# A two-layer hybrid backbone on one core: work reordered at the seams between stages

**Profile.** One profiled execution on the slowest core, in us unless ns is written; L12 is line 12 of the kernel. 1 busy time (PEld: TensorE's weight loads), 2 busy tenths in 40 slices (PEclk: granted clock), 3 DMA queues, 4 the chain that ended last, 5 costly groups with the idle time before them and its releaser, 6 DMA issues. The chain is left out here.

```text
span 2794.5 us, 34830 instructions
## 1 busy us (share of the span) xinstructions
PE 2596.4 (93%) x13281; PEld 2113.9 (76%) x13281; DVE 1478.9 (53%) x1709; ACT 1297.9 (46%) x1677; POOL 772.3 (28%) x346
## 2 busy tenths in 40 slices
PE   6998999999999799998988998896899999999997
PEld 3775888888778688886756786675788888888885
DVE  2576331523523333303566324434788888888886
ACT  2571433232443322213544334254577767767765
POOL 0330443244223344443335545433100000000000
PEclk9999999999999899998989999998899999999998
DMA  7365232123113233322364433322799999999997
GB/s 232 106 212 181 91 91 83 53 91 91 46 61 106 68 98 91 105 91 74 108 214 141 119 93 124 95 90 103 275 375 349 330 365 353 343 340 368 351 324 279
DMA packets 234569, 496.53 MB, mean 178 GB/s; under 512 B 14864, under 2 KB 111408, under 8 KB 234288
## 3 DMA queue, kind: packets, MB, share of 16 engines
q1 hardware_dynamic: 232544, 494.20, 51.9%
q10 hardware_dynamic: 1872, 0.26, 0.1%
HBM read 493.37 MB, written 1.05 MB: 177 GB/s over the span
## 5 line engine op out<-in xcount | busy, mean ns | idle before, releaser
L291 POOL TENSOR_TENSOR unit_lo<-raw_units,unit_hi 128x1024 fp32r<-128x1024 f32 x244 | 596.7, 2467 | 1040.3 <-ACT unit_hi L283 1040.3
L2871 DVE TENSOR_TENSOR moe_unit_lo<-moe_raw,moe_unit_hi 128x2048 fp32r<-128x2048 f32 (+1 forms) x283 | 612.0, 2175 | 102.7 <-ACT moe_unit_hi L2865 99.8
L2865 ACT ACTIVATE moe_unit_hi<-moe_raw 128x2048 fp32r<-128x2048 f32 (+1 forms) x280 | 509.1, 1821 | 218.1 <-PE bank L311 217.2
L283 ACT ACTIVATE unit_hi<-raw_units 128x1024 fp32r<-128x1024 f32 x246 | 246.5, 1052 | 428.3 <-PE bank L311 427.4
L309 PE MATMUL bank<-unit_hi,hT_hi 128*128 128x256 f32 (+1 forms) x1168 | 418.4, 358 | 23.5 <-issue 13.3
L311 PE MATMUL bank<-unit_hi,hT_lo 128*128 128x256 f32 (+1 forms) x1168 | 397.4, 340 | 0.0
L310 PE MATMUL bank<-unit_lo,hT_hi 128*128 128x256 f32 (+1 forms) x1168 | 397.4, 340 | 0.0
L309 PE MATMUL bank<-moe_unit_hi,xe_T_hi 128*128 128x512 f32 (+1 forms) x768 | 290.2, 378 | 1.1 <-DVE xe_T_lo L2902 1.1
L310 PE MATMUL bank<-moe_unit_lo,xe_T_hi 128*128 128x512 f32 (+1 forms) x768 | 286.6, 373 | 0.0
L311 PE MATMUL bank<-moe_unit_hi,xe_T_lo 128*128 128x512 f32 (+1 forms) x768 | 286.0, 372 | 0.0
L309 PEld LDWEIGHTS bank<-unit_hi,hT_hi 128*128 128x128 f32 x1168 | 224.1, 192 | 70.0 <-issue 39.2
(11 more groups left out here) (403 smaller groups left out, 4214.4 us busy)
## 6 DMA issues: line engine op xcount, KB each, us to landing
moe_raw<-in_moe_w SPq DMA_DIRECT2D x224, 1024.0 KB, 7.3
raw_units<-in_w_in SPq DMA_DIRECT2D x160, 512.0 KB, 3.7
moe_raw<-in_moe_w SPq DMA_DIRECT2D x64, 768.0 KB, 4.3
ada_unit<-in_ada_w SPq DMA_DIRECT2D x40, 1024.0 KB, 5.2
raw_units<-in_ffn_w SPq DMA_DIRECT2D x66, 512.0 KB, 3.8
raw_units<-in_w_branch SPq DMA_DIRECT2D x48, 512.0 KB, 3.6
ada_first<-in_ada_w SPq DMA_DIRECT2D x8, 1024.0 KB, 13.9
raw_units<-in_w_out SPq DMA_DIRECT2D x16, 512.0 KB, 3.6
```

The source lines that it names most:

```text
L283: act.activation(half_of(view(whi, g), half), half_of(view(raw, g), half), ACT.Copy).then_inc(hi_ready, 1)
L291: eng.tensor_tensor(lo, whole, hi.bitcast(F32), ALU.subtract).then_inc(lo_ready, 1)
L2865: act.activation(moe_hi[:, at_unit % RING, 0:n], moe_raw[:, at_unit % SLOTS, 0:n], ACT.Copy).then_inc(hi_m, 1)
L2871: dve.tensor_tensor(moe_lo[:, at_unit % SLOTS, 0:n], moe_raw[:, at_unit % SLOTS, 0:n], moe_hi[:, at_unit % RING, 0:n].bitcast(F32), ALU.su ...
```

**Starting point.**

- median of the runs: 2798.11 us
- profiled execution: 2795.84 us, span 2794.5 us
- mean granted clock of TensorE: 0.972
- PE busy: 2596.4 us (93%)
- DVE busy: 1478.9 us (53%)
- ACT busy: 1297.9 us (46%)
- POOL busy: 772.3 us (28%)
- moved from memory: 493.37 MB, 177 GB/s over the span
- `unit_lo` on POOL, 128x1024: 244 times, mean 2467 ns
- `unit_hi` on ACT, 128x1024: 246 times, mean 1052 ns
- matmul of 512 columns with `unit_hi`: about 0.39 us each, one started every 0.23 us at full clock

**Task.**

```python
def mixer_sublayer(...):
    hc = rms_norm(xc, n_pre) * (1 + mods_c[1]) + mods_c[0]
    hx = rms_norm(x, n_pre) * (1 + mods_x[1]) + mods_x[0]
    proj = jnp.concatenate([hc, hx], axis=1) @ w_in
    ...
    ret_c, ret_x = retention_branch(...)
    ssd_c, ssd_x = ssd_branch(...)
    att_c, att_x = window_attention_branch(...)
    y = merge_branches([ret, ssd, att], gate_logits, w_branch, w_out)
    return ..., x + mods_x[2] * rms_norm(y, n_post)

def merge_branches(outs, gate_logits, w_branch, w_out):
    br = jnp.einsum('btnw,nwd->btnd', jnp.stack(outs, axis=2), w_branch)
    g = jax.nn.sigmoid(gate_logits).reshape(..., N_BRANCH, D_MODEL)
    return jnp.sum(g * br, axis=2) @ w_out

def swiglu(h, w1, w3, w2):            # layer 0; layer 1 routes each token to 2 of 8 such experts
    return (jax.nn.silu(h @ w1) * (h @ w3)) @ w2
```

**Change tried.** Waits for a unit's low part are made for each half. In both layers the gate projection of the retention branch begins before `inter_out`. The transposes of the first half of `merged` move into merge 2, the others behind the first half unit of the output projection. The first round of the up-projection takes its two units one after the other. ACT's copy of a unit is moved in `decays_act`, in `PostNorm.act` and in `ffn_up`. The filler of attention gets other weights, and its slot 1 stands ahead of `score(1)`.

```diff
+        def lo_of(pe, g, k, n=4):
+            if k in (0, n // 2):
+                pe.wait_ge(lo_ready, 2 * g + 1 + (k > 0))
         def project_half(pe, g, u, banks, tiles, src=None, ready=None):
-            pe.wait_ge(lo_ready, 2 * (g + u + 1))
             w = [view(whi, g + u), view(wlo, g + u)]
             for k in range(4):
                 kk = 4 * u + k
+                lo_of(pe, g + u, k)
...
# merge, branch 2 only
                         for g in range(a0 + 2, b0 + 1)[2 * b:2 * b + 2]:
                             split_hi(act, g)
+                    for f in range(4):
+                        outT_hi(act, tiles, f, turned, hi_out)
...
                 for b in range(2):
+                    for f in range(4 if whole and b else 0):
+                        outT_lo(dve, tiles, f, hi_out, parts)
...
                     project_half(pe, g, 0, banks, tiles, outT, None if b else ready)
+                    if b and whole:
+                        turn_to_outT(pe, merged, tiles, range(4), lambda f: (merged_out, n), turned, parts)
...
# decays_act
             act.activation(t2, t2, ACT.Ln).then_inc(lg_act, 1)
+            between()                      # split_hi(act, a0 + 2)
             act.wait_ge(lg_dve, 3)
...
# ret_gate
                 pe.wait_ge(mix.mixed, mix.n_mixed)
-                pe.wait_ge(mix.inter_out, mix.n_inter)
-                gate_products(pe, l, a0, tiles)
+                if l == 0:
+                    w = [view(x, a0) for x in (whi, wlo)]
+                    for j, tile in enumerate(tiles):
+                        if j == 2:
+                            pe.wait_ge(mix.inter_out, mix.n_inter)
+                        for k in range(4):
+                            if j == 0:
+                                lo_of(pe, a0, k)
+                            last = three(pe, ps[j][:, :], ...)
+                    last.then_inc(unit_used, 1)
+                    project_half(pe, a0, 1, range(n), tiles)
+                else:
+                    for b in range(2):
+                        if b:
+                            pe.wait_ge(mix.inter_out, mix.n_inter)
+                        project(pe, a0 + 2 * b, range(n * b, n * b + n), tiles)
...
# attention
-        ATT_TAIL = [0, 0]
+        ATT_WEIGHTS = [[0, 2], [3, 6]]
-            gates = Filler(l, "gf", tiles, ACT.Copy, [ATT_TAIL[l]] + [1] * att_slots(tiles))
+            gates = Filler(l, "gf", tiles, ACT.Copy, ATT_WEIGHTS[l] + [1] * (att_slots(tiles) - 1))
+                pe.wait_ge(turned_out, turns[2])
                 fill.pe(pe, 0)
                 turn(2)
...
+                    if n == 0:
+                        fill.pe(pe, slot)
                     if n + 1 < len(jobs):
                         score(n + 1)
-                    fill.pe(pe, slot)
+                    if n:
+                        fill.pe(pe, slot)
...
# PostNorm.act
                 for j in range(0, self.n, 2):
-                    if j == self.n - 2:
+                    if self.n == 2:
                         between()
...
                     self.x_root(act, j)
+                    if j == self.n - 4:
+                        between()
                     self.x_square(act, j + 1)
...
# out_project
-                turn_to_outT(pe, merged, tiles, range(KD), lambda f: (before.merged_out, n * (f // 4 + 1)), turned, parts)
                 pe.wait_ge(parts, 4)
                 project_half(pe, a0, 0, range(n), tiles, outT)
+                turn_to_outT(pe, merged, tiles, range(4, KD), lambda f: (before.merged_out, 2 * n), turned, parts)
                 pe.wait_ge(parts, KD)
...
# ffn_up
                 act.sem_inc(silu_out, 2)
+                norm.modulate(act, range(4))
                 up_hi(0, 0)
-                norm.modulate(act)
+                norm.modulate(act, range(4, KD))
                 up_hi(0, 1)
...
-                pe.wait_ge(lo_ready, 2 * (a0 + 2))
-                for k in range(KD):
-                    norm.ready(pe, k)
-                    for u in range(2):
-                        wh, wl = view(whi, a0 + u), view(wlo, a0 + u)
+                for u in range(2):
+                    wh, wl = view(whi, a0 + u), view(wlo, a0 + u)
+                    for k in range(KD):
+                        lo_of(pe, a0 + u, k, KD)
+                        if u == 0:
+                            norm.ready(pe, k)
                         for j in range(2):
...
-                        if k == KD - 1:
-                            last.then_inc(unit_used, 1)
-                    norm.turn(pe, k + 4)
+                        if u == 0:
+                            norm.turn(pe, k + 4)
+                    last.then_inc(unit_used, 1)
```

More of the change, by code:

```diff
@@ L411, in pe @@
                     if half == 0:
-                        if j == 0:
-                            pe.wait_ge(lo_ready, 2 * (g + 1))
                         if piece >= len(self.banks):
@@ L417, in pe @@
                     tok = slice(self.tiles[j] * P, (self.tiles[j] + 1) * P)
+                    if j == 0:
+                        pe.wait_ge(lo_ready, 2 * g + 1 + half)
                     for kk in range(4 * half, 4 * half + 4):
@@ L424, in project_last @@
         def project_last(pe, g, banks, tiles, src, tile_done):
-            pe.wait_ge(lo_ready, 2 * (g + 2))
             w = [view(whi, g + 1), view(wlo, g + 1)]
@@ L429, in project_last @@
                 for k in range(4):
+                    if j == 0:
+                        lo_of(pe, g + 1, k)
                     a = [h[:, 4 + k, tile * P:(tile + 1) * P] for h in src]
@@ L992, in _ @@
                                 for k in range(4):
+                                    if m == 0:
+                                        lo_of(pe, g, k)
                                     last = product(k, m)
@@ L1457, in merge @@
             block = Part()
+            if whole:
+                turned, hi_out, parts = (stage_sem(s) for s in ("turned", "hi_out", "parts"))
+                block.turned, block.hi_out, block.parts = turned, hi_out, parts
             @block.sync
@@ L1602, in ret_decays, with decays_act @@
             return decay, wts, gam, logs, t1, t2, tmp
-        def decays_act(act, lg_dve, lg_act, exps_done):
+        def decays_act(act, lg_dve, lg_act, exps_done, between):
             decay, wts, gam, logs, t1, t2, tmp = ret_decays()
@@ L1666, in _ @@
                 split_hi(act, a0 + 1)
-                decays_act(act, lg_dve, lg_act, exps_done)
+                decays_act(act, lg_dve, lg_act, exps_done, lambda: split_hi(act, a0 + 2))
                 for n in range(4):
-                    for u in range(2):
+                    for u in range(0 if n else 1, 2):
                         split_hi(act, a0 + 2 * n + u + 2)
@@ L1926, in _ @@
                 pe.wait_ge(mix.mixed, mix.n_mixed)
-                pe.wait_ge(mix.inter_out, mix.n_inter)
-                gate_products(pe, l, a0, tiles)
+                if l == 0:
[4 more added lines that the diff above has]
+                        for k in range(4):
+                            if j == 0:
+                                lo_of(pe, a0, k)
+                            last = three(pe, ps[j][:, :], [h[:, k, of_tile(tile)] for h in hT], [x[:, k, :] for x in w],
+                                         k == 0, False)
+                    last.then_inc(unit_used, 1)
[5 more added lines that the diff above has]
+                        project(pe, a0 + 2 * b, range(n * b, n * b + n), tiles)
                 turn_to_outT(pe, o, tiles, range(KD), lambda f: (gated, n * (f // 4 + 1)), turned, parts, LATE_BANKS)
@@ L2370, in out_project @@
             routed = l == DEPTH - 1
-            names = ("rows_sum", "rows_out", "turned", "hi_out", "parts", "tile_done", "router_in", "moe_rows_sum", "moe_rows_out")
-            (rows_sum, rows_out, turned, hi_out, parts, tile_done, router_in, moe_rows_sum, moe_rows_out) = (
+            names = ("rows_sum", "rows_out", "tile_done", "router_in", "moe_rows_sum", "moe_rows_out")
+            (rows_sum, rows_out, tile_done, router_in, moe_rows_sum, moe_rows_out) = (
                 stage_sem(s) for s in names)
+            turned, hi_out, parts = before.turned, before.hi_out, before.parts
             MOE_BANKS = [2, 3, 6, 7]
@@ L2412, in _ @@
                 split_hi(act, a0 + 1)
-                for f in range(KD):
+                for f in range(4, KD):
                     outT_hi(act, tiles, f, turned, hi_out)
@@ L2459, in _ @@
                 for u, j in last_two(n):
-                    pe.wait_ge(lo_ready, 2 * (a0 + 2 + u + 1))
                     w = [view(x, a0 + 2 + u) for x in (whi, wlo)]
@@ L2463, in _ @@
                         kk = 4 * u + k
+                        if j == 0:
+                            lo_of(pe, a0 + 2 + u, k)
                         last = three(pe, ps[4 + j][:, :], [h[:, kk, of_tile(tiles[j])] for h in outT],
```

**Outcome.** Change in run time: -1.4%.

The changed kernel takes 2756.43 us (median of 4 runs, 2754.85 to 2761.97) against 2796.45 us for the kernel before, timed beside it. The ratio is 0.9855, 95% interval 0.9843 to 0.9867: 40.0 us faster, with 2772.5 us forecast and 2762 as the lower bound. The profiled execution has a span of 2754.3 us, 40.2 us less than before.

What follows compares the result with a forecast made beforehand. PE, busy 93% of the span, was taken to bound the kernel. Savings summed to 29.5 us, less 4 for waits that come back, giving 2772.5 us, range 2762 to 2785.

Steps and rivals of the forecast that it cites:

- a wait that goes shortens the time: Whole kernel: PE's waits at the seams lie on the path, so removing one saves time unless another takes its place.
- Low parts of units: Twelve PE waits ended by a unit's low part, 15.0 us together, 5.7 the longest; most were to go.
- copy ahead of the decay exponentials: Start of retention, layer 1: ACT's copy moved before the decay exponentials removes most of the longest wait, about 5 us.
- waits by half: The other low-part waits, each under a us and shorter than POOL's 2.47 us per half unit, mostly go: 6 us.
- The retention gate: Retention gate, both layers: PE starts at 541.1 instead of 544.3, saving 2.5 to 3 us a layer, 5 us.
- First up-projection round: Up-projection: the 4.7 us wait for the second round's low part goes, the 4.5 us hT_lo wait falls to 2: 7 us.
- The earlier copy in the post-norms: Post-norms: ACT's copy made earlier gives about 1 us in each of two places, 2 us.
- the change might end slower: Two norm seams: POOL beside DVE's norm and transposes doubles the 4.5 us wait, other gains lost: 2807 us; slower 0.02.
- Merged transposes: Output projection: layer 1's 5.1 us outT_lo wait falls to 1.5 or less, layer 0 about even: 3.5 us.
- Attention's filler: Attention: part of its 4.9 us wait is filled with steps missing between later transposes: 1 us.
- The 4 us taken off for waits that come back: Deduction of 4 us for waits returning at the next unit: POOL needs 5 us, PE takes 5.4 for two tiles.

**Why the prediction was wrong.**

**The main cause of the measured outcome.** The change made the kernel 40.0 us faster, and the forecast was 25.6 below the 2798.11 us measured first. The sum counted only PE's waits. It put 25.5 us of idle time as the gain, and idle time did fall by 26.7. But the same 13281 matmuls also took 13.5 us less busy time, a term that the forecast left out. An estimated 10 us of it, worked out below from the traces, come from the clock: TensorE spent less time at the lower of its two clock levels, and the mean granted clock rose from 0.972 to 0.978. The step that failed is "a wait that goes shortens the time", taken at the wait's own length. In this kernel a wait of 5 us was often followed by useful matmuls at a granted clock of 0.50.

That this is a second price of the idle time, and not another effect, was shown by filling two waits of the kernel before with matmuls that nobody reads. Nothing useful could start earlier, yet after the 4.7 us wait the granted clock was 1.00 instead of 0.50, the stretch became 3.0 us shorter, the one with the 5.7 us wait 2.5 us, and the kernel 3.9 us faster in the median (ratio 0.9981 to 0.9999, so 0.3 to 5.3 us). Parts put back alone returned both prices in their own stretches: the up-projection 7.4 us of idle and 2.9 of busy time, the low-part waits with the decay copy 9.9 and 4.0, the merged transposes 4.2 and 2.1. The changed kernel has 3.0, 4.0 and 3.2 us less busy time in those stretches, 10.2 of the 13.5. The trace of before showed the hint: a mean granted clock of 0.972, and eights among the nines in the slices around those seams.

The Trainium skill, TensorE: Matmul & The Clock Gate, section "HAM oscillation — how this bites in real kernels", puts the penalty of a throttled time at that time times (1 - 1.2/2.4). With 156 and 121 us at the lower level that would be an estimated 17.5 us for this change. The traces of this case give less, as a good part of that time was idle: PE was busy for 90.2 of the 156 us and for 70.7 of the 121, half of whose difference is 9.8 us. The rest of the 13.5 is not put down to a cause by any run.

**What stays open.** 3.7 us of the 13.5 came in the state-space branch of layer 1, where the change took no wait away. The same instructions took 98.4 or 98.5 us in four profiles and 102.1 or 103.5 in the other four, at granted clocks of 0.98 and of 0.93 or 0.92, with the same busy times on the other engines within 0.3 us. The kernels with the old up-projection were all long. But the changed kernel with filled norm waits was long too, so that the order of the up-projection decides it is not shown. Nor do single profiles say how often the changed kernel has the short form. Three moves were never put back alone: the copy in the post-norms, attention's filler, and the copy in the decay stage apart from the waits by half.

**Low parts of units** (forecast 11 us: copy ahead of the decay exponentials 5, waits by half 6). Right, and larger: all 15.0 us went. Of the eleven shorter waits, which the forecast read as under a us each, three were 1.0, 1.1 and 1.6 us. Putting both back restored 9.9 us of idle time in one stretch alone. The two were not undone separately, so how they share it was not measured.

**The retention gate** (forecast 5 us for two layers). The size was close, the reading was wrong. The forecast held that the subtraction of 538.55 to 543.64 made the low part of the gate's first unit and so kept PE from starting. The changed kernel's timeline shows otherwise:

```profile
538.12 1.89 PE L1872 MATMUL bank<-ret_state,ret_qT 128*128 128x256 f32 x8
...
538.60 2.00 ACT L283 ACTIVATE unit_hi<-raw_units 128x1024 fp32r<-128x1024 f32 x2
...
539.66 0.58 PE L309 MATMUL bank<-unit_hi,hT_hi 128*128 128x512 f32 x1
539.72 5.20 POOL L291 TENSOR_TENSOR unit_lo<-raw_units,unit_hi 128x1024 fp32r<-128x1024 f32 x2 [15.11 <-ACT unit_hi L283]
```

PE starts at 539.66, before that subtraction has begun, so it belongs to the second unit and the whole 5.45 us wait could go. What the early start gained was then partly waited for behind it: 1.9 and 1.7 us at the transposes of layer 0, and 4.2 us in layer 1 for the low part of the third unit, which ACT copies only after its squares. With the gate alone put back the kernel was 6.4 us slower, some 3.5 us in each layer.

**First up-projection round** (forecast 7 us). Held: the 4.7 us wait went and the 4.5 us wait for hT_lo fell to 1.8, 7.4 in all. With this part put back the kernel was 16.9 us slower, 10.3 of it in its own stretch.

**The earlier copy in the post-norms** (forecast 1 us in each of two places). Failed: PE's waits for the normed tiles ahead of the up-projection of layer 0 stayed at 7.4 against 7.5 us, and the down-projection's stretch grew by 0.4. The timeline of the changed kernel ahead of the up-projection suggests why for the first:

```profile
905.09 2.97 DVE L716 TENSOR_SCALAR normed<-xres,small 128x1024 f32<-128x1024 f32 x1
905.10 5.18 POOL L291 TENSOR_TENSOR unit_lo<-raw_units,unit_hi 128x1024 fp32r<-128x1024 f32 x2 [11.55 <-ACT unit_hi L283]
...
908.59 2.25 DVE L716 TENSOR_SCALAR normed<-xres,small 128x1024 f32<-128x1024 f32 x1
...
916.39 0.75 DVE L716 TENSOR_SCALAR normed<-xres,small 128x1024 f32<-128x1024 f32 x1
...
917.20 1.12 PE L768 MATMUL bank<-constants,normed 128*128 128x128 f32 x4 [5.66 <-DVE normed L716]
```

The earlier copy makes POOL's two subtractions earlier, and they run beside DVE's normalisation of the first two tiles, which takes 2.97 and 2.25 us instead of the 0.75 it takes alone, 3.7 us more. In the kernel before, POOL ran beside DVE here too, but later, beside one update of `xres`, which took 2.83 us instead of 1.28. What ACT gained, DVE lost. That is read from the timelines; no run put this copy back alone. It is also how the forecast said that the change might end slower, with 4.5 us more of waits at each of two such seams: POOL did run beside DVE's norm, but the waits did not grow.

**Merged transposes** (forecast 3.5 us). Held: the 5.1 us wait fell to 1.5, and with the transposes put back 4.2 us of idle time (and 2.1 of busy time) came back in layer 1; the kernel was 7.3 us slower.

**Attention's filler** (forecast 1 us). Wrong in sign for layer 1. The idle time in the stretch of attention went from 16.7 to 18.1 us there, although 2.2 us of waits for low parts had gone from it. The 4.9 us wait for the exponentials gave way to 4.4 us for a filler's bank and to more waits between transposes. This is read from the two traces; the filler was not put back alone.

**The 4 us taken off for waits that come back.** Too little: 4.2, 4.4 and 3.6 us of new waits, 12.2 together. But the waits that went were also larger than forecast, 15.0 against 11 us at the low parts and 10.9 against 5 at the gate, so that the sum of the idle time came out within 1.2 us. That it did so is partly errors that cancel.

**What to carry to other kernels.**

Where TensorE bounds a kernel and a wait of some microseconds is followed at once by matmuls, read the granted clock of the stretch behind it: here the time given back was the wait and about a half more (40.2 us for 26.7 us of idle time, with 3.7 us of it in a stretch where the cause stays open). Judge each part by idle and busy time between fixed matmuls of the two traces, since medians of parts put back (16.9, 21.9, 7.3 and 6.4 us, 52.5 together for a change worth 40.0) don't add up: parts lean on each other, and stretches away from the edit change as well. And when a copy is moved earlier, look at what the engine it feeds will then run beside.

**What the runs showed of the hardware.**

Matmuls that nobody reads can make a kernel faster: 40 of them, about 9 us of work in two waits, took 3.9 us off (0.3 to 5.3). But 65 in two other waits, with transposes and a wait of 2.1 or 2.2 us between them and the next product, gained nothing at one place and 1.3 us at the other, where they overran by 1.1, and the kernel with them was 6.1 us slower. A DVE scaling of 128x1024 float32 took 0.75 us alone and up to 2.97 us where POOL's subtraction overlapped it.
